# Decoder layer on eight cores: chunk-major activations, residual sums kept in the x buffers, longer reload rows on another queue, embedding passes reordered

### What does this kernel compute?

```python
    x = x + _rmsnorm(merged @ w_out.astype(x.dtype), g_post_mix)
    h2 = _rmsnorm(x, g_pre_ffn)
    f = (jax.nn.silu(h2 @ w_gate) * (h2 @ w_up)) @ w_down
    x = x + _rmsnorm(f, g_post_ffn)
    x = x + jax.nn.sigmoid(x @ w_ple_gate) * (p @ w_ple)
```

### Which lines change?

- `x1s` and `fsc` are laid out chunk by chunk, so that several blocks of one chunk are adjacent in each partition's row.
- The sum y + x of `post2_pair` is written into the x buffer, no longer into the y buffer; the store to `x1s` and the products for `h2T` read it there. There are three x buffers in place of two, and a buffer's next load stands after that store. One buffer for the squares of the projection in place of two.
- The SwiGLU activations are one array per chunk (`actc`), and x1 is reloaded into the first part of it (`x2c`).
- `post5_a` reloads x1 in four transfers of four blocks, and f in transfers of two blocks, all issued by SyncE; three f buffers of two blocks replace six of one.
- An embedding pass is split: the matmuls and the sigmoid (`main5`), then one or two `post5` calls of the third chunk, then the product, the sum and the store (`fin5`). These calls stand behind passes 2 to 11 in place of 3 to 10. Six y buffers replace eight, four sigmoid buffers replace three.

```diff
-            y, xv = yp_[(c * 8 + q) % NYP][:, :, 0:n], xp_[q % 2][:, :, 0:n]
+            y, xv = yp_[(c * 8 + q) % NYP][:, :, 0:n], xp_[(c * 8 + q) % 3][:, :, 0:n]
             for j in range(2):
                 S.stt("dve", y[:, j, :], y[:, j, :], g1T[:, 2 * q + j:2 * q + j + 1], rs1[:, 0:n], ALU.mult, ALU.mult)
-            S.tt("dve", y, y, xv, ALU.add)
-            if q + 2 < 8:
-                xtl(c, q + 2)
+            S.tt("dve", xv, y, xv, ALU.add)
+            y = xv
...
-            S.dma("act", x1s[c * 8 + q][:, 0:2 * n].rearrange("p (a n) -> p a n", a=2), y)
+            S.dma("act", x1s[c][:, 2 * q * n:(2 * q + 2) * n].rearrange("p (a n) -> p a n", a=2), y)
             for j in range(2):
...
+            if q + 3 < 8:
+                xtl(c, q + 3)
...
-        actT = [A.view(a, [128, T], BF16) for a in act_at]
+        ac_at = (o_R1 + 2 * 44 * 736, o_R1, o_R1 + 44 * 736)
+        actc = [A.view(ac_at[c], [128, 44, CH[c][1]], BF16) for c in range(3)]
...
+        x2c = [A.view(ac_at[c], [128, 16, CH[c][1]], F32) for c in range(3)]
...
+        def fl5(c, q):
             n = CH[c][1]
-            S.dma("sp", fr5[b % 6][:, 0:n], fsc[c * 16 + b][:, 0:n])
+            S.dma("sp", fr5[q % 3][:, 0:2 * n], fsc[c][:, 2 * q * n:(2 * q + 2) * n])
 
         def post5_a(c):
             n = CH[c][1]
-            t0 = CH[c][0]
-            for b in range(0, 16, 2):
-                d = A.big[0:128, act_at[2 * b] // 4:act_at[2 * b] // 4 + 4 * (T // 2)].rearrange("p (a b) -> p a b", a=4)
-                S.dma("act", d[:, :, t0 // 2:(t0 + n) // 2],
-                      x1s[c * 8 + b // 2][:, 0:2 * n].rearrange("p (a n) -> p a n", a=4))
-            for b in range(6):
-                fl5(c, b)
+            for q in range(4):
+                S.dma("sp", x2c[c][:, 4 * q:4 * q + 4, :].rearrange("p a n -> p (a n)"), x1s[c][:, 4 * q * n:(4 * q + 4) * n])
+                if q < 3:
+                    fl5(c, q)
...
+            s_ = sg[it % 4][:, 0:n]
             S.act(s_, pg, AF.Sigmoid)
+            return s_, pp
+
+        def fin5(it, b, c, s_, pp):
+            n = CH[c][1]
+            y_ = yb[it % 6][:, 0:n]
             S.tt("dve", s_, s_, pp, ALU.mult)
-            S.tt("dve", two(y_), two(s_), x2v(c, b), ALU.add)
+            S.tt("dve", y_, s_, x2c[c][:, b, :], ALU.add)
             S.dma("sp", y_out[c * 16 + b][:, 0:n], y_)
...
+        todo = iter(range(16))
         for it, (b, c) in enumerate(seq):
-            main5(it, b, c)
+            s_, pp = main5(it, b, c)
             if it == 1:
                 post5_b(2)
-            if 3 <= it < 11:
-                post5(2, 2 * it - 6)
-                post5(2, 2 * it - 5)
+            if it >= 2:
+                for _ in range((1, 2, 1, 2, 2, 1, 2, 2, 1, 2)[it - 2] if it < 12 else 0):
+                    post5(2, next(todo))
+            fin5(it, b, c, s_, pp)
```

More of the change, by code:

```diff
@@ L384, in build @@
     mS = dout("mS", [4, NSEQ])
-    x1s = nc.dram_tensor("x1s", [24, 128, 736], F32).ap()
-    fsc = nc.dram_tensor("fsc", [48, 128, 368], F32).ap()
+    x1s = nc.dram_tensor("x1s", [3, 128, 16 * 368], F32).ap()
+    fsc = nc.dram_tensor("fsc", [3, 128, 16 * 368], F32).ap()
     with contextlib.ExitStack() as st:
@@ L1303, in pairv @@
             return A.view(a, [128, 2, 368], F32)
[L1305 to L1309, removed]
+        prs = [pairv(a) for a in pr_at]
+        acc1, acc2, sqa, sqb = prs[0], prs[1], prs[2], prs[3:5]
+        yp_, xp_ = prs[5:5 + NYP], prs[5 + NYP:8 + NYP]
         rs1 = unit(o_samp_end + 12288)
@@ L1326, in xtl @@
         def xtl(c, q):
-            S.dma("sp", xp_[q % 2][:, :, 0:CH[c][1]], dpair(xT_in, c, q))
+            S.dma("sp", xp_[(c * 8 + q) % 3][:, :, 0:CH[c][1]], dpair(xT_in, c, q))
         mmp = [0]
@@ L1343, in mm2 @@
             else:
-                sq = sqa[q % 2][:, :, 0:n]
+                sq = sqa[:, :, 0:n]
                 S.act(sq, pv, AF.Square)
@@ L1384, in post2_a @@
         def post2_a(c):
-            xtl(c, 0)
-            xtl(c, 1)
+            for q in range(3):
+                xtl(c, q)
             acc1_add(c)
@@ L1420, in build @@
                     w2(A.view(a_wo + q * 8192, [128, 4096], BF16), wgu_t[q])
-        act_at = [o_R2 + i * 2176 for i in range(16)] + [o_R1 + i * 2176 for i in range(24)] \
-            + [a_w1 + i * 2176 for i in range(4)]
-        actT = [A.view(a, [128, T], BF16) for a in act_at]
+        ac_at = (o_R1 + 2 * 44 * 736, o_R1, o_R1 + 44 * 736)
+        assert ac_at[0] + 44 * 704 == a_w1 + 8704
+        actc = [A.view(ac_at[c], [128, 44, CH[c][1]], BF16) for c in range(3)]
         NW = 4
@@ L1495, in build @@
             S.tt("dve", u_, pu, r_, ALU.mult)
-            S.tt("dve", actT[fc][:, t0:t0 + n], s_, u_, ALU.mult)
+            S.tt("dve", actc[c][:, fc, :], s_, u_, ALU.mult)
             if 1 <= it < 8:
@@ L1516, in build @@
         dun = [unit(a) for a in un_at[0:15]]
-        fst, fr5, acc3, sq3, rs3 = dun[0:3], dun[3:9], dun[9:12], dun[12:14], dun[14]
+        fst, acc3, sq3, rs3 = [dun[7], dun[8], dun[9]], dun[10:13], [dun[13], dun[14]], dun[6]
+        fr5 = [A.view(a_s + i * 2 * UNIT, [128, 736], F32) for i in range(3)]
         nfs = [0]
@@ L1537, in down @@
             for kc in range(44):
-                S.mm(pb, w_[:, kc, :], actT[kc][:, t0:t0 + n], kc == 0, kc == 43)
+                S.mm(pb, w_[:, kc, :], actc[c][:, kc, :], kc == 0, kc == 43)
             a3 = acc3[c][:, 0:n]
@@ L1545, in down @@
             S.copy("act", f_, pb)
-            S.dma("act", fsc[c * 16 + b][:, 0:n], f_)
-        def fl5(c, b):
+            S.dma("act", fsc[c][:, b * n:(b + 1) * n], f_)
+        def fl5(c, q):
             n = CH[c][1]
-            S.dma("sp", fr5[b % 6][:, 0:n], fsc[c * 16 + b][:, 0:n])
+            S.dma("sp", fr5[q % 3][:, 0:2 * n], fsc[c][:, 2 * q * n:(2 * q + 2) * n])
         def post5_a(c):
             n = CH[c][1]
-            t0 = CH[c][0]
-            for b in range(0, 16, 2):
-                d = A.big[0:128, act_at[2 * b] // 4:act_at[2 * b] // 4 + 4 * (T // 2)].rearrange("p (a b) -> p a b", a=4)
-                S.dma("act", d[:, :, t0 // 2:(t0 + n) // 2],
-                      x1s[c * 8 + b // 2][:, 0:2 * n].rearrange("p (a n) -> p a n", a=4))
-            for b in range(6):
-                fl5(c, b)
+            for q in range(4):
+                S.dma("sp", x2c[c][:, 4 * q:4 * q + 4, :].rearrange("p a n -> p (a n)"), x1s[c][:, 4 * q * n:(4 * q + 4) * n])
+                if q < 3:
+                    fl5(c, q)
         def post5_b(c):
@@ L1567, in post5 @@
             t0, n = CH[c]
-            f_, x_ = fr5[b % 6][:, 0:n], x2v(c, b)
+            f_, x_ = fr5[(b // 2) % 3][:, (b % 2) * n:(b % 2 + 1) * n], x2c[c][:, b, :]
             S.stt("dve", f_, f_, g3T[:, b:b + 1], rs3[:, 0:n], ALU.mult, ALU.mult)
[L1570 to L1573, removed]
+            S.tt("dve", x_, x_, f_, ALU.add)
+            if b % 2 == 1 and b // 2 + 3 < 8:
+                fl5(c, b // 2 + 3)
+            S.copy("act", x2T[:, b, t0:t0 + n], x_)
         wpt_at = [wd_at[i] + k * 4608 for i in range(3) for k in range(2)]
@@ L1603, in build @@
             post5_a(c)
-        yb = [unit(act_at[32] + i * UNIT) for i in range(8)]
-        sg = [unit(act_at[32] + (8 + i) * UNIT) for i in range(3)]
+        ey = ac_at[2] + 16 * 368 * 4
+        yb = [unit(ey + i * UNIT) for i in range(6)]
+        ey = ac_at[1] + 16 * 368 * 4
+        sg = [unit(ey + i * UNIT) for i in range(4)]
         def main5(it, b, c):
@@ L1617, in main5 @@
                 S.mm(pg, w[:, kc, :], x2T[:, kc, t0:t0 + n], kc == 0, kc == 15)
-            s_ = sg[it % 3][:, 0:n]
-            y_ = yb[it % 8][:, 0:n]
+            s_ = sg[it % 4][:, 0:n]
             S.act(s_, pg, AF.Sigmoid)
+            return s_, pp
+        def fin5(it, b, c, s_, pp):
+            n = CH[c][1]
+            y_ = yb[it % 6][:, 0:n]
             S.tt("dve", s_, s_, pp, ALU.mult)
-            S.tt("dve", two(y_), two(s_), x2v(c, b), ALU.add)
+            S.tt("dve", y_, s_, x2c[c][:, b, :], ALU.add)
             S.dma("sp", y_out[c * 16 + b][:, 0:n], y_)
         seq = [(b, c) for c in range(3) for b in range(6)] + [(b, c) for b in range(6, 16) for c in range(3)]
+        todo = iter(range(16))
         for it, (b, c) in enumerate(seq):
-            main5(it, b, c)
+            s_, pp = main5(it, b, c)
             if it == 1:
                 post5_b(2)
-            if 3 <= it < 11:
-                post5(2, 2 * it - 6)
-                post5(2, 2 * it - 5)
+            if it >= 2:
+                for _ in range((1, 2, 1, 2, 2, 1, 2, 2, 1, 2)[it - 2] if it < 12 else 0):
+                    post5(2, next(todo))
+            fin5(it, b, c, s_, pp)
             if c == 2 and b + 6 < 16:
```

### What does the profiler show before the change?

The page is one execution under the profiler, slowest core; times in us unless marked ns, Lnnn a source line. Parts: engine busy times, 40 slices in busy tenths (PEclk is TensorE's granted clock), DMA queues, the critical chain, the costliest instruction groups (busy, mean ns, idle before and its releaser), DMA issues.

```text
span 2549.2 us, 50369 instructions; the slowest of 8 cores (2536.9 to 2549.2 us)
## 1 busy us (share of the span) xinstructions
PE 2408.9 (94%) x18175; PEld 1486.4 (58%) x18175; DVE 902.8 (35%) x1758; ACT 523.1 (21%) x925; POOL 229.8 (9%) x407
## 2 busy tenths in 40 slices
PE   5999999899899999999988999999999999999489
PEld 4655875695454444445645665556556666666245
DVE  3552136215662111111556444444444300003553
ACT  5221025104422111111553000000001011112321
POOL 1010115212520000000000000000000000000000
PEclk9999999999999999999999999999999999999799
DMA  9231713690683434444266677777778644447663
GB/s 250 71 67 25 116 28 43 113 163 11 109 145 63 84 79 97 91 90 84 92 161 154 154 177 176 183 174 184 178 179 194 148 104 107 95 96 170 186 148 87
DMA packets 126569, 310.76 MB, mean 122 GB/s; under 512 B 11570, under 2 KB 67890, under 8 KB 112946
## 3 DMA queue, kind: packets, MB, share of 16 engines
q0 software_dynamic: 40144, 163.66, 37.4%
q1 hardware_dynamic: 62114, 117.13, 14.6%
q10 hardware_dynamic: 24064, 26.74, 3.1%
HBM read 407.63 MB, written 63.50 MB: 185 GB/s over the span
## 4 chain that ended last, share of the span: by engine, by line
PE 86%; DVE 4%; DMA 4%; issue 2%; ACTq 1%; ACT 1%; POOL 0%; DVEq 0%; SPq 0%; POOLq 0%
PE ps L138 85%; DVE big L162 2%; DVE big L183 2%; ACTq L135 1%; PE ps L142 1%; DMA x1s<-big 1%; DMA big<-spoolT 1%; ACT big L159 1%; DMA big<-wk_t 1%; DMA big<-wu_t 1%; DMA big<-wq_t 0%; DVE big L176 0%; DMA big<-x 0%; ACT big L187 0%; POOL big L162 0%
## 5 line engine op out<-in xcount | busy, mean ns | idle before, releaser
L138 PE MATMUL ps<-big 128*128 128x368 bf16 (+10 forms) x17696 | 2387.7, 295 | 109.8 <-DVE big L162 37.9
L138 PEld LDWEIGHTS ps<-big 128*128 128x128 bf16 (+3 forms) x17696 | 1456.3, 99 | 1019.6 <-issue 196.9
L162 DVE TENSOR_TENSOR big<-big 128x368 f32<-128x368 f32 (+13 forms) x518 | 288.4, 561 | 424.3 <-ACT big L159 363.2
L162 DVE TENSOR_TENSOR big<-ps,big 128x368 f32<-128x368 f32 (+5 forms) x295 | 182.1, 620 | 375.9 <-PE ps L138 359.8
L159 ACT ACTIVATE big<-ps 128x512 f32<-128x512 f32 (+7 forms) x255 | 130.0, 511 | 760.6 <-PE ps L138 730.8
L159 ACT ACTIVATE big<-big 128x368 f32<-128x368 f32 (+8 forms) x218 | 134.3, 616 | 693.7 <-DVE big L162 669.7
L162 DVE TENSOR_TENSOR big<-big,ps 128x512 f32<-128x512 f32 (+5 forms) x152 | 77.7, 513 | 415.5 <-PE ps L138 338.8
L183 DVE SCALAR_TENSOR_TENSOR big<-big,ps 128x1024 f32<-128x1024 f32 (+1 forms) x128 | 128.9, 1007 | 11.8 <-PE ps L138 10.5
L135 POOL DMA_DIRECT2D big<-wgu_t x44 | 23.3, 529 | 749.3 <-PE ps L138 731.8
L162 POOL TENSOR_TENSOR big<-big 128x1 f32<-128x1 f32 (+3 forms) x117 | 77.9, 666 | 106.7 <-ACT big L159 94.5
L188 DVE CAST big<-ps 128x384 bf16<-128x384 f32 (+4 forms) x44 | 21.0, 478 | 159.3 <-PE ps L138 158.5
(11 more groups left out here) (38 smaller groups left out, 277.4 us busy)
## 6 DMA issues: line engine op xcount, KB each, us to landing
big<-wgu_t POOLq DMA_DIRECT2D x44, 1024.0 KB, 9.6
big<-sC SPq DMA_DIRECT2D x64, 512.0 KB, 5.0
CS<-big SPq DMA_DIRECT2D x64, 512.0 KB, 5.9
big<-wmg_t POOLq DMA_DIRECT2D x16, 1792.0 KB, 11.4
big<-wdn_t POOLq DMA_DIRECT2D x16, 1408.0 KB, 10.5
big<-x SPq DMA_DIRECT2D x16, 1024.0 KB, 9.8
big<-sC POOLq DMA_DIRECT2D x64, 256.0 KB, 6.6
big<-wpg_t POOLq DMA_DIRECT2D x16, 576.0 KB, 10.0
```

The costliest lines, as they stand in the source:

```text
L138: return self.add("pe", lambda e: e.matmul(out, lhsT, rhs, start=start, stop=stop, **kw), w=[out], r=[lhsT, rhs])
L162: return self.add(eng, lambda e: e.tensor_tensor(out, in0, in1, op), w=[out], r=[in0, in1])
```

### How long did it take before?

| what | value |
|---|---|
| time, median of 3 runs | 2559.39 us (2558.81 to 2562.18) |
| the profiled execution's own time | 2550.83 us |
| its span on the slowest core (core 1) | 2549.2 us |
| spans of the eight cores | 2536.9 to 2549.2 us |
| TensorE busy | 2408.9 us, 94% |
| VectorE busy | 902.8 us, 35% |
| ScalarE busy | 523.1 us, 21% |
| moved by DMA | 310.76 MB in 126569 packets, 67890 of them under 2 KB |
| chain that ended last | TensorE 86%, VectorE 4%, DMA 4%, issue 2%, ScalarE's queue 1% |

### Faster or slower?

New time over old: 0.9927, so faster.

The changed kernel takes 0.9927 of the time of the kernel before (95% interval 0.9899 to 0.9954): 2558.81 us, the median of five, become about 2540 us, 19 us less (12 to 26). Three of the five timed executions of the changed kernel had one or both dies at a lower clock and are left out; the two that count took 2532.97 and 2544.68 us. The prediction was 2512 us.

The account below looks back on a forecast made before the run. TensorE was taken to bound the kernel nearly everywhere except between 2340 and 2460 us. Gains of 45 us there and 2 us at the output projection gave 2559 - 47 = 2512 us, range 2492 to 2540 us.

Parts of the forecast that it names:

- The embedding passes: Where last down products meet first embedding passes: about 3.1 us a pass against some 2.85 us of matmuls, formerly 4.52 us.
- ScalarE's 30.00 us for issuing eight reloads: Second chunk's x1 reloads: ScalarE could not empty PSUM banks while issuing them, causing TensorE's first idle stretch.
- the 46 us start to fall at once: Between 2340 and 2460 us: TensorE's idle time of 17.5, 17.5 and 11.1 us shrinks once SyncE issues the reloads.
- 10 to 12 us as left of the 56: Same stretch: remainder from VectorE's passes and the third chunk's f and x1 loads, so 45 us gained.
- Queue and row length: Second chunk's x1 reloads: given to SyncE in rows of 5.9 KB, they no longer make ScalarE wait.
- The projection stage: Output projection: ScalarE waited 24.7 us for x1 stores, VectorE 19.6 us for x; 2 us of gain expected.
- The first wait goes: Output projection: ScalarE's 24.7 us wait for x1 stores vanishes, since the y buffer is free after the sum.
- The way to the other side: Projection waits in series lose 35 us, late SyncE reloads leave 20 us of gain: about 2574 us; chance of slower 0.04.

### Why the prediction missed

The forecast was 47 us less: 45 from the stretch where the last down products meet the first embedding passes, 2 from the output projection. The time fell by 19 us, from two executions that differ: 2532.97 us is 26 us less, and the one of 2544.68 us ended on a core whose granted clock stood at 0.81 for some 140 us near its end. On its six cores with the full clock at the end the last stage, from the store of the first chunk's last f block to the end, became 25.2 us shorter (249.4 to 224.2 us).

Of this gain 10.6 us came from the new order of the embedding passes, since with the old order put back alone the stage took 234.8 us; the other 14.6 us fall to the rest of the change by subtraction. The main cause of the gain being 20 us smaller than forecast: the wait for the second chunk's reloads did not go, it moved from ScalarE to VectorE. While x1 and f of that chunk are fetched, six loads of embedding weights share the DMA engines, and VectorE waits 18 to 22 us for f. With those loads left out alone, VectorE's wait was 0.2 to 2.4 us and the stage took 204.2 us, 45.2 us less than before the change, which is what the forecast had put there.

- Which way, and where: right. The time fell, at the place named.
- The embedding passes, forecast at about 3.1 us each instead of 4.52 us: right. They took 3.00 us, and the old order put back brought back 4.56 us.
- ScalarE's 30.00 us for issuing eight reloads: right as an observation. But the step from there, that with this wait gone "the 46 us start to fall at once", failed. It took the second chunk's data to be ready once nobody waited to issue its transfers, and put a wait for f and x1 only with the third chunk. The second chunk's data was short instead: VectorE waited 18 to 22 us for its f, and its last x1 reload landed 70 to 72 us behind that store in the kernel before, still 63 to 72 us behind it in the changed one, and 49 to 52 us only with the weights' loads left out.
- So the term "10 to 12 us as left of the 56" (46 us of idle time and some 10 us for the lower clock) was the mis-sized one. On core 1 TensorE's idle time in that stage went from 45.9 to 26.0 us, of which one standstill is 20.3 us, and its busy time for the same matmuls from 199.1 to 195.5 us, 3.6 us of clock regained; without the weights' loads they were 8.7 and 192.4 us. About 33 of the 56 us were left, an estimate from these numbers.
- Two rows of the kernel before spoke of it. The DMA engines were busy 0.90 of the time in the 40 us of the first standstill. And the same eight transfers of short rows had taken ScalarE only 5.89 us for the first chunk, so that 30.00 us was not simply a price for issuing them.
- Queue and row length, which the forecast took to remove ScalarE's wait: either alone came within about 2 us. With long rows issued by ScalarE, 2.55 us to issue, the stage took 226.3 us; with short rows issued by SyncE 226.0 us. Both undone at once, with the new passes kept, was not tried, so that the 14.6 us (25.2 - 10.6) belong to the pair of them is argued, not shown.
- The projection stage, forecast at 2 us: from its first row sum to the store the mean went from 1027.8 to 1026.8 us, 1 us, with cores of one run up to 7 us apart, so the size is about right but not clear of that spread. "The first wait goes" was wrong: ScalarE waited 17.0 us for x1 stores in the changed kernel too, on the core where it was 24.7 us, because the new scratch layout makes each store of a chunk overlap the others of it in the kernel's own range test. With an exact test that wait was gone, VectorE still waited 16.5 us for x on that core, and the stage took 1026.1 us, no less by more than the cores differ.
- The way to the other side, late reloads on one queue: half of it happened. The reloads were late, though not because of the queue: with x1 issued by ScalarE again the stage took 226.3 us, and with all eight f loads issued at once VectorE still waited 16.5 to 21.8 us for f.

### What carries over to other kernels?

A wait to issue transfers can be the wait for the data in another place. Before it is counted as gained, ask what the bytes themselves need: add up everything that the DMA engines must move in that stretch, weights for the next stage included, and look at their busy share. If it is near 1, a freed engine only hands its wait to the consumer of the data. The weights of the next stage are then the first candidate to move to a stretch with slack, which was not tried here. The order of a few short VectorE operations behind the matmuls of a pass was worth 10.6 us here, where the other queue alone was worth about 2. And when two kernels are compared from a mark to the end, the mark must be at the same point of the work in both: here the issue of a reload moved by 6.8 us when another engine issued it.

### What did the runs show of the hardware?

- How long an engine was held in issuing transfers hung on their pieces and on the traffic beside them. In the kernel before, the second chunk's eight reloads, in rows of 736 bytes, held ScalarE for 30.00 us while the embedding weights were loaded; the third chunk's eight of the same rows, behind those loads, took 8.08 us, and the first chunk's, in rows of 704 bytes, 5.89 us. Four in rows of 5.9 KB, issued by ScalarE beside the weights' loads, took 2.55 us. SyncE was held too: two reloads of short rows took it 12.54 us in the same traffic.
- In the profiled execution of the changed kernel cores 6 and 7 ran at a lower clock near the end: core 6 took 117.76 us for its last 631 matmuls where core 1 needed 98.97 us. Core 6 and then core 1 in the stage from 2409 to 2509 us; the third number from the end is the granted clock:

```profile
2409.00:2509.00 100.00, 99.53 (x535) 58.19 (x536) 32.85 (x62) 14.53 (x31) 5.29 (x10) 0.81 0.52 116
```

```profile
2409.00:2509.00 100.00, 96.90 (x617) 60.89 (x618) 41.21 (x78) 18.62 (x40) 5.29 (x10) 0.98 0.58 127
```

A level of 0.81 of full speed, held for 100 us and more with TensorE busy nearly all the time, is neither of the two levels of 1.2 and 2.4 GHz. It began at 2396 us, some 17 to 29 us behind the standstill, on these two cores, and not on the six others, which stood still as long; why is open. It cost core 6 about 19 us, three quarters of the gain in the last stage, and core 7 set the time of that execution. The Trainium skill, "TensorE: Matmul & The Clock Gate", Part 1, tells of a limiter that takes a whole die to 13/16 of full speed. The level agrees; but cores 4 and 5 of the same die show 0.99 from 2400 to 2520 and to 2535 us of their own time, so that it was not the whole die here.
